# Delta rule's gate columns first, their exponentials inside hgrn, norms by square root and reciprocal

## The diff under test

Seen in the diff: the gate columns (piece 6) become the first token-major units, and one (g = 0) or two (g = 1) more units are multiplied before the first level; sigmoid's and softplus' exponentials and the softplus logarithm are formed within hgrn; the norms take a square root on ScalarE and a reciprocal on VectorE in place of logarithm and exponential; the first decay row (`gate_rows(0)`) is formed before the norms, and TensorE multiplies it before it waits for them; z's silu comes after the last unit.

```diff
@@ -83,7 +83,9 @@
 
-FIRST_UNITS = [4, 4]
+FIRST_UNITS = [5, 6]
+
+ALPHA_DONE = 2
 
@@ -488,9 +490,9 @@
 
-        TM_UNITS = [[((k,), u) for k in range(7) for u in range(2)],
-                    [unit for k in (0, 2, 4) for unit in (((k,), 0), ((k,), 1), ((k, k + 1), 2), ((k + 1,), 0), ((k + 1,), 1))]
-                    + [((6,), u) for u in range(3)]]
+        TM_UNITS = [[((k,), u) for k in (6, *range(6)) for u in range(2)],
+                    [((6,), u) for u in range(3)]
+                    + [unit for k in (0, 2, 4) for unit in (((k,), 0), ((k,), 1), ((k, k + 1), 2), ((k + 1,), 0), ((k + 1,), 1))]]
 
@@ -1006,7 +1008,7 @@
                 level(lv)
-            pe.wait_ge(p.tm_read, n)
+            pe.wait_ge(p.tm_read, 2 * n)
             pe.wait_ge(q.lev_read, lev_all(g))
@@ -1017,8 +1019,6 @@
             read_state(1)
-            for b in range(units_before(g, 6) + 3, units):
-                token_major(b)
             if n == 3:
@@ -1042,9 +1042,7 @@
 
-            pe.wait_ge(q.qk_ready, 8)
             pe.wait_ge(q.sum_read, 8)
-            pe.wait_ge(q.gates_ready, 1)
 
@@ -1054,6 +1052,7 @@
                 nc.tensor.matmul(ps[:, b, :], ones, ug, start=True, stop=True).then_inc(q.row_bank, 1)
+                pe.wait_ge(q.qk_ready, 8)
                 for h in range(GH):
@@ -1192,6 +1191,7 @@
             products(0)
+            pe.wait_ge(q.gates_ready, 1)
             products(1)
@@ -1652,6 +1652,13 @@
             ins.then_inc(q.bprime, 1)
+
+            v.wait_ge(project.tm_read, n)
+            if g == 0:
+                v.wait_ge(project.params_ready, 16)
+            V.tensor_tensor(gg_[:, 0:n * GH].rearrange("p (t h) -> p t h", t=n), tm[:, 0:n, T_BA + 4:T_BA + 8],
+                            per_head(gdn_par[:, 4:8], n), ALU.add).then_inc(q.v_done, done.up())
+            assert done.n == ALPHA_DONE
             if g == 1:
@@ -1778,8 +1785,6 @@
             new_states(1)
-            if g == 0:
-                v.wait_ge(project.params_ready, 16)
             v.wait_ge(q.g_ready, 1)
@@ -1800,31 +1805,39 @@
             now = BEGINS[g]["gdn"]
-            ba = tm[:, 0:n, T_BA:T_BA + 8]
+
+            def h3(ap):
+                return ap.rearrange("p (h n) -> p h n", h=GH)
+
             g3 = gg.rearrange("p (t h) -> p t h", t=n)
-            V.tensor_tensor(g3, ba[:, :, 4:8], per_head(gdn_par[:, 4:8], n), ALU.add).then_inc(q.alpha, 1)
-            v.wait_ge(q.bexp, 1)
             V.tensor_scalar(beta, beta, 1.0, None, ALU.add).then_inc(q.v_done, done.up())
...
             V.reciprocal(beta, beta).then_inc(q.v_done, done.up())
-            v.wait_ge(q.soft, 1)
-            if g == 0:
-                v.wait_ge(q.nega, 1)
             V.scalar_tensor_tensor(gg, gg, 0.0, gt, ALU.max, ALU.add).then_inc(q.v_done, done.up())
...
             V.tensor_tensor(g3, g3, heads(const("valid")[:, 2 * g:2 * g + n], GH), ALU.mult).then_inc(q.gate_ready, 1)
+
+            def gate_rows(a):
+                V.tensor_tensor(h3(ug), per_head(upto), heads(gg[:, a * GH:(a + 1) * GH]), ALU.mult).then_inc(q.ug_ready, 1)
+
+            v.wait_ge(q.gate_ready, 1)
+            gate_rows(0)
             for u in range(n):
...
                 e.until(now + 2 + u)
-            e.until(now + 10)
-            for j in range(8):
-                v.wait_ge(q.norm_ready, j + 1)
-                ins = V.scalar_tensor_tensor(conv[:, j, 0:W], conv[:, j, 0:W], P ** -0.5 if j < 4 else 1.0, grs[j][:, 0:W], ALU.mult, ALU.mult)
-                ins.then_inc(q.qk_ready, 1)
-                e.until(now + 12 + j)
+            e.until(now + 6)
+            for j in range(9):
+                if j < 8:
+                    v.wait_ge(q.sum_read, j + 1)
+                    V.reciprocal(grs[j][:, 0:W], grs[j][:, 0:W]).then_inc(q.v_done, done.up())
+                if j:
+                    v.wait_ge(q.v_done, done.n - (j < 8))
+                    ins = V.scalar_tensor_tensor(conv[:, j - 1, 0:W], conv[:, j - 1, 0:W], P ** -0.5 if j <= 4 else 1.0, grs[j - 1][:, 0:W], ALU.mult, ALU.mult)
+                    ins.then_inc(q.qk_ready, 1)
+                    e.until(now + 7 + j)
             v.wait_ge(q.gates_bank, 1)
@@ -1837,14 +1850,8 @@
 
-            def h3(ap):
-                return ap.rearrange("p (h n) -> p h n", h=GH)
-
             def col(ap, a):
                 return heads(ap[:, a * GH:(a + 1) * GH])
-
-            def gate_rows(a):
-                V.tensor_tensor(h3(ug), per_head(upto), heads(gg[:, a * GH:(a + 1) * GH]), ALU.mult).then_inc(q.ug_ready, 1)
 
@@ -2016,7 +2023,6 @@
             now += 20
-            gate_rows(0)
             log_decay(0)
@@ -2674,7 +2680,8 @@
             ins.then_inc(q.k_ready, 1)
-            token_major(1)
+            for b in range(1, n):
+                token_major(b)
             a.wait_ge(q.bprime, 1)
@@ -2682,9 +2689,15 @@
             A_.activation(E, E, ACT.Exp, scale=-1.0).then_inc(q.a_done, done.up())
+            a.wait_ge(q.v_done, ALPHA_DONE)
+            beta, gg, gt = (b[:, 0:n * GH] for b in (beta_, gg_, gt_))
+            A_.activation(gt, gg, ACT.Abs).then_inc(q.a_done, done.up())
+            a.wait_ge(q.a_done, done.n)
+            A_.activation(gt, gt, ACT.Exp, scale=-1.0).then_inc(q.a_done, done.up())
             a.wait_ge(q.a_done, done.n)
             A_.activation(E, E, ACT.Ln, bias=1.0).then_inc(q.lf, 1)
-            for b in range(2, units_before(g, 0)):
+            A_.activation(gt, gt, ACT.Ln, bias=1.0)
+            for b in range(n, units_before(g, 0)):
                 token_major(b)
@@ -2693,6 +2706,11 @@
                 A_.activation(E_, E_, ACT.Exp, scale=-1.0).then_inc(q.ediff, 1)
+                if lv == 1:
+                    a.wait_ge(project.tm_read, n)
+                    A_.activation(beta.rearrange("p (t h) -> p t h", t=n), tm[:, 0:n, T_BA:T_BA + 4], ACT.Exp, scale=-1.0)
+                    if g == 0:
+                        A_.activation(gdn_par[:, 0:4], gdn_par[:, 0:4], ACT.Exp)
                 for b in range(units_before(g, lv - 1), units_before(g, lv)):
@@ -2707,7 +2725,6 @@
             token_major(units_before(g, 6) + 1)
-            A_.activation(tm[:, 0:n, T_Z:T_Z + 512], tm[:, 0:n, T_Z:T_Z + 512], ACT.Silu).then_inc(q.a_done, done.up())
 
@@ -2726,9 +2743,9 @@
             token_major(units_before(g, 6) + 2)
+            a.wait_ge(project.tm_read, units)
+            A_.activation(tm[:, 0:n, T_Z:T_Z + 512], tm[:, 0:n, T_Z:T_Z + 512], ACT.Silu).then_inc(q.a_done, done.up())
             square(1)
-            for b in range(units_before(g, 6) + 3, units):
-                token_major(b)
             inverse_root(0)
@@ -2740,13 +2757,6 @@
             now = BEGINS[g]["gdn"]
-            ba = tm[:, 0:n, T_BA:T_BA + 8]
-            A_.activation(beta.rearrange("p (t h) -> p t h", t=n), ba[:, :, 0:4], ACT.Exp, scale=-1.0).then_inc(q.bexp, 1)
-            if g == 0:
-                A_.activation(gdn_par[:, 0:4], gdn_par[:, 0:4], ACT.Exp).then_inc(q.nega, 1)
-            a.wait_ge(q.alpha, 1)
-            softplus_tail(a, q, done, gt, gg, q.soft)
-
             def square(j):
@@ -2757,14 +2767,10 @@
                 a.wait_ge(q.sum_bank, j + 1)
-                A_.activation(grs[j][:, 0:W], ps[:, j % NORMS, 0:W], ACT.Ln, bias=eps).then_inc(q.sum_read, 1)
+                A_.activation(grs[j][:, 0:W], ps[:, j % NORMS, 0:W], ACT.Sqrt, bias=eps).then_inc(q.sum_read, 1)
                 if j + NORMS < 8:
...
                 e.until(now + 3 + j)
-            for j in range(8):
-                a.wait_ge(q.sum_read, j + 1)
-                A_.activation(grs[j][:, 0:W], grs[j][:, 0:W], ACT.Exp, scale=-0.5).then_inc(q.norm_ready, 1)
-                e.until(now + 12 + j)
             a.wait_ge(q.gates_bank, 1)
```

More of the change, by code:

```diff
@@ L648, in build @@
                        "row_bank gram_bank kv_bank gd_ready gdt_bank a_ready at_bank kv_read am_ready x_ready y_ready y_bank xx_bank "
-                       "t_ready w_bank w_ready qg_ready s_ready vn_bank vn_ready ds_bank o_bank o_scaled v_done a_done norm_ready "
-                       "soft gexp_ready eg_ready diff_ready edt_ready atf_ready osq oss ors bexp alpha nega o_done sample_pe sample_act sample_vec")
+                       "t_ready w_bank w_ready qg_ready s_ready vn_bank vn_ready ds_bank o_bank o_scaled v_done a_done "
+                       "gexp_ready eg_ready diff_ready edt_ready atf_ready osq oss ors o_done sample_pe sample_act sample_vec")
         mla = named(1, "loads latent_ready latent_out csq css crs lat_bank lat_ready a_bank sq ssum rs rows_ready v_ready t_bank "
```

## What the kernel has to compute

```python
h = rms_norm(x, p['norm_mix'])
(a_qkv, a_z, a_beta, a_alpha, b_f, b_i, b_q, b_g, c_qa, c_kva, c_kpe) = jnp.split(h @ p['w_in'], ...)
conv = jax.nn.silu(causal_conv(a_qkv, ...))
aq = l2_norm(aq)      # x * rsqrt(sum(x^2) + eps), per head of 128
ak = l2_norm(ak)
beta = jax.nn.sigmoid(a_beta)
g = -jnp.exp(p['gdn_a_log']) * jax.nn.softplus(a_alpha + p['gdn_dt_bias'])
o_a, new_gdn = gated_delta_chunked(aq, ak, av, g, beta, gdn_s0)
o_a = rms_norm(o_a, p['gdn_norm']) * jax.nn.silu(a_z)
```

## The kernel as it stood

| | |
|---|---|
| median of 3 runs | 3716.88 us |
| the profiled execution's own time | 3706.84 us |
| its span in the profile | 3705.0 us |
| TensorE matmul busy | 2331.4 us (63%) |
| VectorE busy | 2315.4 us (62%) |
| GpSimd busy | 2145.2 us (58%) |
| ScalarE busy | 772.1 us (21%) |
| DMA, mean over the span | 344 GB/s |
| GpSimd's first wait for expert numbers | 370.8 us |

### One profiled run, no edit

How to read it: one execution, slowest core, us unless ns; L and a number is a source line. 1 busy time by engine, 2 the same in 40 slices (tenths; PEclk the granted TensorE clock), 3 DMA queues, 4 the chain that set the end, 5 groups by cost and what they waited for, 6 DMA issues and landing times. The chain is left out here.

```text
span 3705.0 us, 41068 instructions
## 1 busy us (share of the span) xinstructions
PE 2331.4 (63%) x13264; PEld 1488.8 (40%) x13264; DVE 2315.4 (62%) x6515; ACT 772.1 (21%) x2089; POOL 2145.2 (58%) x2180
## 2 busy tenths in 40 slices
PE   7779469767789437657578648767789400333344
PEld 6668467545356126435245236535356100000011
DVE  3553987778823897877622697887823899444400
ACT  3422243221220422221200423221220410000000
POOL 0000355656755666667766665556756767677775
PEclk9888789868899769878689869878899755655587
DMA  4103789879999989999999999889999999999999
GB/s 165 40 21 109 300 294 368 339 294 346 348 344 409 398 341 409 401 342 405 391 398 409 406 358 398 317 319 366 371 389 409 383 353 409 409 409 404 409 409 359
DMA packets 356441, 1273.79 MB, mean 344 GB/s; under 512 B 44714, under 2 KB 51946, under 8 KB 351492
## 3 DMA queue, kind: packets, MB, share of 16 engines
q0 software_dynamic: 313344, 1140.99, 79.2%
q1 hardware_dynamic: 42884, 130.17, 9.3%
HBM read 1265.91 MB, written 4.31 MB: 343 GB/s over the span
## 5 line engine op out<-in xcount | busy, mean ns | idle before, releaser
L3116 POOL DMA_INDIRECT slots<-in_peer_expert_u,table x1010 | 989.8, 980 | 980.5 <-DVE table L2373 370.8
L3116 POOL DMA_INDIRECT slots<-in_peer_expert_v,table x1005 | 992.5, 988 | 447.1 <-issue 272.8
L1533 PE MATMUL ps<-slots,band 128*32 128x512 f32 x4020 | 709.1, 775 | 653.4 <-DMA slots<-in_peer_expert_v,table 571.0
L2500 DVE SCALAR_TENSOR_TENSOR slots<-slots,ps 128x1024 f32<-128x1024 f32 x557 | 662.7, 1218 | 155.5 <-DMA slots<-in_peer_expert_u,table 145.9
L1533 PEld LDWEIGHTS ps<-slots,band 128*32 128x32 f32 x4020 | 158.2, 129 | 1032.7 <-issue 1007.3
L2493 DVE SCALAR_TENSOR_TENSOR slots<-slots,xe 128x512 f32<-128x512 f32 x706 | 447.7, 687 | 46.2 <-DMA slots<-in_peer_expert_u,table 44.5
L901 PE MATMUL ps<-region_h,region_w 128*128 128x256 f32 (+1 forms) x1024 | 251.1, 404 | 13.5 <-DVE table L2464 13.5
L1473 PE MATMUL ps<-region_h,region_w 128*128 128x256 f32 (+1 forms) x1024 | 252.4, 400 | 0.0
L942 PE MATMUL ps<-arena,region_h 128*128 128x256 f32 (+5 forms) x1120 | 227.7, 379 | 23.3 <-ACT region_t L2662 19.6
L901 PEld LDWEIGHTS ps<-region_h,region_w 128*128 128x128 f32 x1024 | 200.6, 196 | 57.1 <-issue 13.8
L1473 PEld LDWEIGHTS ps<-region_h,region_w 128*128 128x128 f32 x1024 | 191.7, 192 | 76.5 <-issue 40.7
(11 more groups left out here) (501 smaller groups left out, 3861.7 us busy)
## 6 DMA issues: line engine op xcount, KB each, us to landing
region_w<-in_w_in SPq DMA_DIRECT2D x64, 512.0 KB, 6.9
region_w<-in_peer_w_query SPq DMA_DIRECT2D x64, 512.0 KB, 7.1
arena<-in_w_in SPq DMA_DIRECT2D x20, 1024.0 KB, 8.6
slots<-in_peer_expert_u,table POOLq DMA_INDIRECT x1010, 8.5
slots<-in_peer_expert_v,table POOLq DMA_INDIRECT x1005, 9.0
arena<-in_w_out SPq DMA_DIRECT2D x12, 1024.0 KB, 10.1
region_h<-in_w_out SPq DMA_DIRECT2D x4, 1024.0 KB, 7.2
region_v<-in_peer_sub_keys SPq DMA_DIRECT2D x8, 512.0 KB, 25.1
```

The lines of the kernel that those rows point to most:

```text
L1533: mm = nc.tensor.matmul(ps[32 * j:32 * j + 32, 6 + half_, :], window(m % BAND, row), row_at((1, m), k.g)[:, half_ * 512:(half_ + 1) * 512] ...
L2500: V.scalar_tensor_tensor(rows, rows, 1.0, held, ALU.mult, ALU.mult, accum_out=own).then_inc(x_.u_free, 1)
L3116: G.indirect_dma_start(row_at(what, k.g), None, rows, bass.IndirectOffsetOnAxis(ap=numbers, axis=0)).then_inc(loaded[slot], 16)
```

## A guess before measuring

Bound by the trunk alone in stage one, by the trunk sharing VectorE with dot products, DMA busy, later. First stage 0; later three times 7 times 0.6, 12 us, less DMA waits, +9 us: 3726 us, range 3704 to 3744.

## Measured

New time over old: 1.0032, so close to no change.

The changed kernel takes 3721.94 us (median of 16 runs), the kernel before 3710.49 us over as many runs beside it. The ratio is 1.0032, with a 95% interval of 1.0023 to 1.0041, so it is slower by about 12 us. The profiled execution has a span of 3721.7 us against 3705.0 us.

The account below looks back on a forecast made before the run.

Parts of the forecast that it names:

- The cause it named: Start of the delta rule: eight reciprocals 256 or 288 columns wide on VectorE, with their products 18 to 20 us.
- the cost in the later stages: Stages two to four: reciprocals come on top of dot products, queue idle only some 5 us of the norms, +10 us each.
- the saving in hgrn: Tail of hgrn, every stage: two narrow projection units leave it, about 3 us less.
- the share that reaches the end: Later three stages: a longer trunk delays the release of gather slots, and about 0.6 of it counts in the end.
- The price of one reciprocal: VectorE, norms: 7 ns a column carried on from narrow reciprocals, 1.9 us for 256 columns and 2.2 us for 288.
- The first stage: Nothing runs beside the trunk, every microsecond counts: norms +3 us after the early row, hgrn -3 us, sum 0.
- the early row: Delta rule's start: first decay row no longer waits behind the norms, which end some 6 us later; gives 3 us back.
- something more off for waits: Later stages: some of the 12 us falls into waits for the DMA, so +9 us is taken.
- The way in which it might have been faster: Reciprocals at 0.4 us each: every stage 6 to 8 us shorter, kernel about 3700 us; faster by over 0.2% given 0.25.

## Looking back

### Why the prediction was right, and where it was not

The forecast was 3726 us, 9 us slower; measured are 12 us slower. The cause it named is the cause: forming the delta rule's inverse roots by VectorE's reciprocal puts 58.3 us of wide reciprocals into an engine that gates the trunk. With ln and exp put back and the rest of the change kept, the kernel took 3684.44 us instead of 3721.94; with the norms changed alone it took 3742.91 us against 3710.26 for the kernel before; with the reciprocals cut to one column 3690.26 us. The nearness of 9 to 12 us is in part luck: of the steps behind it, the cost in the later stages, the saving in hgrn and the share that reaches the end were all off.

The price of one reciprocal. It was carried on from 155 ns for 1 column and 204 ns for 8, 7 ns a column, to 1.9 and 2.2 us. Measured: 1.734 us at 256 columns and 1.931 us at 288, which is 6.2 ns a column. The slope of instructions some 30 times narrower was right within 14%. A product of the same 256 columns took 0.418 us. "VectorE: DVE Perf Modes" of the Trainium skill (the 8-slice pipeline) says that a reciprocal is an iterative divide with a repeat count of 8; the slope agrees with a cost per column well above a product's, and no run here shows the repeats.

The first stage. It was summed from +3 us in the norms and -3 us in hgrn to 0. The kernels stood within 0.5 us of each other at its end, but not by these terms. The last product ended 4 us later after the start of the delta rule (18.3 against 14.3 us; forecast 6) and the early row gave 2.5 us back (forecast 3), so from hgrn's end to the inverse it was 24.6 us before and 25.5 us after, +0.9 us where +3 was forecast. Hgrn became 1.2 us longer, where 3 us less was forecast. The profiled execution of the changed kernel came to hgrn's levels 3 us sooner, which none of these terms explains: in the six profiled kernels that point lies between 86.7 and 90.7 us, whichever order the units have.

Hgrn. The forecast took 3 us off every stage, because narrow projection units leave its tail. This step failed. In the first stage the tail did shrink, by 3.7 us, but the part ahead of it grew by 4.9 us (from 41.2 to 46.1 us, from the subtraction that hgrn's levels start from to the last level's product). The timeline of TensorE, kernel before, shows why:

```profile
83.77 13.98 PE L942 MATMUL ps<-arena,region_h 128*128 128x256 f32 x64
97.67 1.26 PE L958 MATMUL ps<-arena 64*128 64x128 f32 x16
98.86 3.72 PE L942 MATMUL ps<-arena,region_h 128*128 128x256 f32 x16
```

and the changed kernel:

```profile
85.95 13.68 PE L944 MATMUL ps<-arena,region_h 128*128 128x256 f32 x48 [1.60 <-ACT region_t L2668]
99.56 1.26 PE L960 MATMUL ps<-arena 64*128 64x128 f32 x16
100.75 3.72 PE L944 MATMUL ps<-arena,region_h 128*128 128x256 f32 x16
```

64 wide matmuls fit ahead of the first level before, and now 48 take as long. The 32 narrow ones ahead of them (80.7 to 84.3 us) take about what the 16 wide ones took that they replace. But they use up the first two banks, and TensorE then stands for 1.6 us, until ScalarE gets from its exponentials and table loads to the copy. Behind that its granted clock is half of what it was before. Windows of 6 us, kernel before and then changed kernel (busy of PE, PEld, DVE, ACT, POOL; PEclk, DMA share, GB/s):

```profile
86.00:92.00 6.00, 6.00 (x30) 5.28 (x29) 2.71 (x5) 5.93 (x11) 0.00 (x0) 1.00 0.10 12
```

```profile
86.00:92.00 6.00, 6.00 (x14) 4.83 (x15) 3.36 (x6) 5.71 (x11) 0.00 (x0) 0.50 0.01 3
```

At the clock of 0.50 (the 1.2 GHz level) a wide matmul starts every 0.43 us, at 1.00 (2.4 GHz) every 0.22 us, and that costs 3.3 us; with the 1.6 us of standing it makes the 4.9 us. All four kernels with the new order show such a pause (0.7 to 1.6 us) and a stretch at half the clock behind it, and the two with the old order show neither. What let the clock fall, the pause or the narrow matmuls before it, no run separates. From the first level on every level waits for a wide unit, in both kernels. The units went from one place where TensorE is the limit to another. Over the four stages hgrn changed by +1.2, -2.0, +3.0 and -6.0 us, -4 in all, where -12 was forecast.

The cost in the later stages. The forecast set the reciprocals against some 5 us in which VectorE's queue was idle in each stage's norms, and came to +10 us a stage. This term was too large. In the kernel before, that idle time (the sum of the pauses between VectorE's instructions, from hgrn's end to the inverse) was 7.0, 13.7 and 9.5 us in the second, third and fourth stage, and in the changed kernel 5.2, 3.8 and 2.3 us. So the stretch grew by 12, 2 and 7 us, 21 in all, where 30 was forecast. In the third stage 5.7 of the 13.7 us were waits for gathered rows; with the reciprocals cut to one column they were 12.6 us there, and the stretch hardly became shorter.

How much reaches the end. The forecast counted 0.6 of a longer trunk in the later stages, because the DMA engines were busy for 0.85 to 0.93 of the time, and took something more off for waits. This step failed as well. From the trunk's end to the kernel's end it was 707 to 710 us in all six kernels, though their trunks ended between 2985 and 3079 us. With eight more wide reciprocals a stage than the changed kernel has, 59.5 us in all, the kernel took 3786.97 us, 61 to 65 us more. A gather is issued when a slot is free, and a slot becomes free where the trunk's own program has put the dot product or the weighted sum. So a longer trunk spreads the same gathers over more time (DMA share 0.87 after 0.93 in one stretch), and the last stage's rows are still all to come when it ends. A share of 0.93 is thus no discount on a longer trunk. Work given to VectorE can still be hidden before it lengthens the trunk, where VectorE would have waited for gathered rows; the changed kernel has 5.0 us of such waits left in its norms.

The misses pulled in opposite directions. The forecast had three times 10 - 3 = 7 us for the later stages, 21 in all, of which it counted 0.6 and a little less, 9 us. Measured are 21 us of norms less 5 us of hgrn, 16 us, and they count in full: the trunk lost 16.4 us in those stages in the profiled executions (each one execution; the medians of the whole kernels say +12 us). A cost taken too large, a saving taken too large and a share taken too small came out near the mark together.

The way in which it might have been faster, reciprocals at 0.4 us each and 3700 us in all, was a fair price for that case: with reciprocals of one column, 154 ns, and the norm left out it was 3690 us. What was not priced is the other half on its own. The gate columns first, the exponentials inside hgrn and the first decay row early are together worth 26 us (by the medians) to 29 us (by the ratio), and the norms spent all of it. Which of the three brings how much is not measured; in the first stage's timeline the gates and the early row bring 3 us each.

### What to carry to other kernels

Judge the halves of a change apart: here one saves 26 to 29 us and the other costs 32 us, and the sum tells neither. Before moving elementwise work to another engine, take that engine's cost per column from any narrow instance in the trace, and look at which engine waits for the other: ScalarE was busy for 21% of the span before and VectorE for 62%. Where gathers are released by steps written into the trunk's own program, a high DMA share is no reason to discount a longer trunk; a piece of known length added on purpose shows the share that counts. What does take something off is the time in which the engine waits for rows in that very stretch, stage by stage.

### What the runs showed of the hardware

VectorE's reciprocal costs 6.2 ns a column of 128 lanes (1.734 us at 256, 1.931 us at 288), four times a two-input product of 256 columns (0.418 us), and 154 ns at one column.

In the first stage's hgrn TensorE's granted clock was 0.50 for 6 us after it had multiplied 8 columns at a time for 3.6 us and stood for 1.6 us; with neither ahead of the same matmuls it was 1.00.

A table load on ScalarE took 1.28 us each time (75 loads before, 67 after). "ScalarE: Activation LUTs" of the Trainium skill (What ACT_TABLE_LOAD costs) gives about 1283 ns for the load, which agrees, and with a drain of about 1380 ns some 2.66 us for every switch. No such drain shows here: in the changed kernel the last root ends at 158.89 us, the load begins at 158.91 and the next instruction at 160.20 us, 1.3 us for the whole switch. Its section on table sets has ln and exp in one set, so that ln and then exp need one load. Here a load stands between the norms' ln and exp in all four stages of the kernel before. Its rule, to batch calls by set, agrees with the trace: the start of the delta rule has one load where it had three.
